# Sparse-attention scores of a trunk layer: 64-row query and key slices in place of zero-padded 128-row ones

## The chip, the cores and the metric

The kernel runs on one core of one Trainium2 chip. The metric is device time in microseconds (us) of one execution. TensorE (PE in the rows, PEld for its weight loads), VectorE (DVE), ScalarE (ACT), GpSimd (POOL) and the DMA queues run side by side and wait for each other by semaphores. TensorE's clock has two levels here, 1.2 and 2.4 GHz; the profile gives the granted share of full speed (PEclk).

## The reference, cut to what matters

One transformer-like layer for 1024 prompt tokens and 32 sample tokens (with 128 cached positions): a sparse attention A and a forgetting attention B side by side, an output projection, a cross-attention into 256 memory tokens, and an expert mixer. Everything is float32. The change touches attention A alone:

```python
def dsa_attention(q, qi, wi, k_all, v_all, ki_all, q_pos, k_pos, topk):
    ...                                  # an indexer picks topk keys for each query
    qg = q_b.reshape(b, tb, DSA_KV_HEADS, DSA_HEADS // DSA_KV_HEADS, HEAD_DIM)
    logits = jnp.einsum('btgrd,btkgd->btgrk', qg, kg).astype(jnp.float32) * (HEAD_DIM ** -0.5)
    logits = jnp.where(valid[:, :, None, None, :], logits, -jnp.inf)
    p = jax.nn.softmax(logits, axis=-1).astype(vg.dtype)
    o = jnp.einsum('btgrk,btkgd->btgrd', p, vg)
```

There are 8 query heads of 64 channels and 2 key heads of 64 channels. The first 16 channels of each query and key head are rotated by their position (`rope_partial`).

## The kernel before, in words

`mix_inputs` computes the keys, values and index scores of both attentions. `attention_pairs` then runs twice, first with `fox=True` (attention B), then with `fox=False` (attention A); in the profile the tiles of the second call begin with `d_`. The second call is the stage of the change. It is followed by `memory_and_mixer` and the expert stages, which need its result.

In the stage a loop `j` of four passes takes two query heads at a time. The host has ordered the heads so that the two heads of a pass belong to the two different key heads: head `e=0` lies in partitions 0 to 63 of the projected queries, head `e=1` in partitions 64 to 127, and the key tile `ka` (`k` in the code) holds key head 0 in partitions 0 to 63 and key head 1 in 64 to 127, for all 1184 key positions.

Each pass runs in this order:

- TensorE projects the queries: 3 column groups (`NG`) of 352 tokens, 8 matmuls each (L638), which ScalarE copies to `raw` with the scale (L772). TensorE multiplies `raw` by a constant matrix for the rotation (L698).
- VectorE combines, per column group, the rotated part times the sines (L843) and `raw` times the cosines (L844), and adds the two (L849). The sum goes into `q`, which has a plane for each head: head `e` is written to its 64 partitions of plane `e`, in an instruction of its own. The other 64 partitions of each plane were set to zero before the first pass (L817).
- TensorE waits until all three groups are there (`roped`, L700), and then works through 18 units `u` = (token tile `t`, head `e`): 8 prompt tiles of 128 tokens and one sample tile of 32. `scores` (L642) computes the logits of a unit in PSUM, in chunks of up to 512 keys: a float32 matmul of query plane `e` with all 128 partitions of the keys (L661; the zero half takes the other key head out), and after it, added into the same PSUM columns, a bf16 matmul of a 128x128 identity with the mask of the picked keys (L662). Tile `t` sees 128(t+1) keys, so tiles 0 to 3 have one chunk and tiles 4 to 7 two. A float32 matmul is recorded as two passes, each with its own weight load.
- The scores run two units ahead. In the loop over `u`, TensorE issues `scores(u + 2)`, then the transposes of the probabilities of unit `u` (L731), then the value matmuls of unit `u-1` (L711), and after those of an even unit the transpose of the finished output tile before (L676). VectorE takes the row maxima (L859), ScalarE the exponentials (L782) and the copies of the transposes (L797).

All queues are in program order and nothing is planned at run time. The index scores of `mix_inputs` (L389) are matmuls on 64 partitions, taken from either half by turns (`r = HD * (h % 2)`), and stand between projections on 128 partitions (L403).

Of the kernel before, what the change touches and what calls it, by code (L numbers as in the profile page):

```python
# [10 lines left out]
ALU = mybir.AluOpType  # L11
AX = mybir.AxisListType

P = 128
# [3 lines left out]
NT = T_P + T_S  # L18
# [3 lines left out]
HD = 64  # L22
# [26 lines left out]
def rows_of(t):  # L49
    return P if t < QT - 1 else T_S  # L50

def q_cols(t):

    return slice(t * P, t * P + rows_of(t))
# [497 lines left out]
def attention_pairs(nc, sem, dram, keep, fox):  # L553
# [3 lines left out]
    with ExitStack() as ctx:  # L557
        def sb(name, shape, dt=F32):
            return ctx.enter_context(nc.sbuf_tensor(f"{tag}_{name}", shape, dt))
# [7 lines left out]
        w = sb("w", [P, 2 if fox else 1, KD, P])  # L567

        q = sb("q", [P, 2, NT])  # L570
        k = sb("k", [P, 2, NK]) if fox else keep["ka"]
        raw = None if fox else sb("raw", [P, NT])
        tmp = None if fox else sb("tmp", [P, TG])
        tmp2 = None if fox else sb("tmp2", [P, TG])
# [54 lines left out]
        @block.tensor  # L629
        def _(pe):  # L630
            pe.sem_inc(p_ready, 1)
            pe.sem_inc(qk_ready, 1)
            pe.sem_inc(x_ready, 2)
            pe.sem_inc(pt_ready, 1)

            def project(j, r, wi, g):
                for kk in range(KD):
                    mm = pe.matmul(s_ps[:, r % 4, 0:TG], w[:, wi, kk, :], xn[:, kk, g * TG:(g + 1) * TG],  # L638
                                   start=(kk == 0), stop=(kk == KD - 1))
                mm.then_inc(p_ready, 1)  # L640

            def scores(j, u):  # L642
                t, e = UNITS[u]
                M = rows_of(t)
                first, count = key_cols(t)
                pe.wait_ge(p_exp, j * NU + u + 1)
                settled(t)
                for a in range(0, count, 512):
                    n = min(512, count - a)
                    dst = s_ps[0:M, 2 * (u % 2) + a // 512, 0:n]  # L650
                    last = a + n == count
                    if fox:
                        mm = pe.matmul(dst, q[0:104, e, q_cols(t)], k[0:104, e, first + a:first + a + n],
                                       start=True, stop=not last)
                        if last:

                            m = min(P, M)
                            mm = pe.matmul(dst[:, n - m:n], keep["identb"][0:M, 0:M], keep["causal"][0:M, 0:m],
                                           start=False, stop=True)
                    else:  # L660
                        pe.matmul(dst, q[:, e, q_cols(t)], k[:, first + a:first + a + n], start=True, stop=False)  # L661
                        mm = pe.matmul(dst, keep["identb"][0:M, 0:M],  # L662
                                       mb[0:M, MB_OFF[t] + a:MB_OFF[t] + a + n], start=False, stop=True)
                mm.then_inc(qk_ready, 1)

            def settled(t):

                if t == QT - 1:
                    pe.sem_inc(passed, 1)

            def head_out(j, t):
                M = rows_of(t)
                pe.wait_ge(o_normed, j * NU + 2 * t + 4)
                pe.wait_ge(x_copied, j * QT + t + 1)
                settled(t)
                pe.transpose(x_ps[:, 0:M], opair[0:M, t % 2, :], ident[0:M, 0:M]).then_inc(x_ready, 1)  # L676

            with pe.Fori(0, 4) as j:
                pe.wait_ge(w_ready, (j + 1) * 16)
                pe.wait_ge(p_exp, j * NU + 2)  # L680
                if fox:
                    for r in range(6):
                        if r == 3:
                            pe.wait_ge(k_loaded, (j + 1) * 48)
                        if r >= 4:
                            pe.wait_ge(p_copied, j * copies + r - 3)
                        project(j, r, r // 3, r % 3)
                    pe.wait_ge(p_copied, (j + 1) * copies)
                    pe.wait_ge(bh_ready, j * 2 + 4)
                else:  # L690
                    for g in range(NG):
                        project(j, g, 0, g)
                    for g in range(NG):
                        pe.wait_ge(p_copied, j * copies + g + 1)
                        if g == 2:
                            pe.wait_ge(p_copied, j * copies + 2)
                        bank = (3, 0, 1)[g]
                        pe.matmul(s_ps[:, bank, 0:TG], con[:, C_ROT:C_ROT + P], raw[:, g * TG:(g + 1) * TG],  # L698
                                  start=True, stop=True).then_inc(p_ready, 1)
                    pe.wait_ge(roped, (j + 1) * NG)  # L700
                def values(u):
                    t, e = UNITS[u]
                    M, nb = rows_of(t), len(key_blocks(t))
                    pe.wait_ge(o_normed, j * NU + u + 1)
                    if e == 1:
                        pe.wait_ge(x_copied, j * QT + t + 1)
                    pe.wait_ge(pt_copied, j * NGRP + GROUPS_TO[u + 1] + 2)
                    for i, (b, _) in enumerate(key_blocks(t)):

                        vc = (j * 2 + e) * HD if fox else 512 + e * HD  # L710
                        mm = pe.matmul(o_ps[0:M, u % 2, 0:HD], pt[:, u % 2, i, 0:M],  # L711
                                       vnat[:, b, bass.ds(vc, HD)], start=(i == 0), stop=(i == nb - 1))
                    mm.then_inc(pv_ready, 1)
                    if e == 0 and t >= 1:
                        head_out(j, t - 1)

                scores(j, 0)
                scores(j, 1)
                group = 0  # L720
                for u, (t, e) in enumerate(UNITS):
                    M = rows_of(t)
                    if u + 2 < NU:
                        scores(j, u + 2)
                    pe.wait_ge(p_exp, j * NU + u + 3)
                    n = 0
                    for blocks in groups_of(t):
                        pe.wait_ge(pt_copied, j * NGRP + group + 1)
                        settled(t)
                        for i, (b, kw) in enumerate(blocks):  # L730
                            mm = pe.transpose(t_ps[0:kw, group % 2, i, 0:M],  # L731
                                              pr[0:M, u % 2, P * n:P * n + kw], ident[0:M, 0:M])
                            n += 1
                        mm.then_inc(pt_ready, 1)
                        group += 1
                    if u >= 1:
                        values(u - 1)
                values(NU - 1)
                head_out(j, QT - 1)
# [70 lines left out]
        def _(dve):  # L810
# [1 line left out]
            dve.sem_inc(x_copied, 1)  # L812
            dve.sem_inc(pv_ready, 2)
            dve.sem_inc(o_inv, 2)
            if not fox:
                for e in range(2):
                    dve.memset(q[(1 - e) * HD:(2 - e) * HD, e, :], 0.0)  # L817
            if fox:
                dve.sem_inc(store, 16)
                dve.sem_inc(dropped, 6)  # L820
# [9 lines left out]
            with dve.Fori(0, 4) as j:  # L830
                if fox:
                    for e in range(2):

                        dve.wait_ge(pv_ready, j * NU + 2)
                        dve.tensor_scalar(k[64:104, e, :], gb[64:104, :],
                                          con[64:104, bass.ds(j * 2 + (C_SEL + e), 1)],
                                          None, ALU.mult).then_inc(bh_ready, 1)
                else:
                    for g in range(NG):
                        cols = slice(g * TG, (g + 1) * TG)  # L840
                        bank = (3, 0, 1)[g]
                        dve.wait_ge(p_ready, j * NP_ + g + 5)
                        dve.tensor_tensor(tmp[:, :], s_ps[:, bank, 0:TG], sin[:, cols], ALU.mult).then_inc(rsin, 1)  # L843
                        dve.tensor_tensor(tmp2[:, :], raw[:, cols], cos[:, cols], ALU.mult).then_inc(rcos, 1)  # L844
                        dve.wait_ge(rsin, j * NG + g + 1)
                        dve.wait_ge(rcos, j * NG + g + 1)
                        for e in range(2):
                            half = slice(e * HD, (e + 1) * HD)
                            op = dve.tensor_tensor(q[half, e, cols], tmp[half, :], tmp2[half, :], ALU.add)  # L849
                        op.then_inc(roped, 1)  # L850
                        dve.wait_ge(roped, j * NG + g + 1)

                def row_max(u):
# [37 lines left out]
                for u, (t, e) in enumerate(UNITS):  # L891
                    M = rows_of(t)
# [1457 lines left out]
```

## Time and profile before

| what | value |
|---|---|
| median of 3 runs | 4332.17 us (4315.04 to 4334.81) |
| the profiled execution | 4332.17 us, its span 4330.2 us |
| TensorE busy (matmul) | 3850.3 us (89%) |
| VectorE, ScalarE, GpSimd busy | 2510.2, 994.3, 1605.3 us |
| mean granted TensorE clock | 0.943 |

The span is the time from the first to the last instruction of the profiled execution; 2.0 us of its own time lie outside. A line of the profile such as `L661 PE MATMUL d_s_ps<-ka,d_q 128*128 128x512 f32` gives the source line, the engine, the operation, the tiles written and read, for a matmul the weights as rows*columns, and the shape of the moving operand.

In the rows further down, a line of a timeline holds: start in us, busy time in us, engine, source line, operation, tiles written<-read, shapes, count of merged instructions, and in brackets the idle time of the engine before it and what ended it. A line of a window table holds: stretch, length, then busy us and (count) of PE, PEld, DVE, ACT and POOL, then the granted clock as a share, the DMA share and GB/s. The ends of matmuls are modelled: how long one holds the array is read from the distance between starts, not from its duration.

### The profile page before, as it was taken

The numbers are of one execution on the slowest core, as the hardware profiler recorded it, in microseconds if no ns is written. First come the engines' busy times: TensorE is split into PE (matmuls) and PEld (weight loads), VectorE is DVE, ScalarE is ACT, GpSimd is POOL, SyncE is SP. The second block draws the span as 40 slices with busy tenths as digits, with TensorE's granted clock in tenths as the row PEclk, the third lists the DMA queues.
The fourth block names the chain that finished last, engine by engine and source line by source line (L and its number), as shares of the span: only waits on it lengthen the run. The fifth ranks groups of instructions, "written<-read, shape, count | busy, mean of one in ns | idle before, by whom it ended". The sixth has DMA issues, their size and how long they took to land. (4 is left out here: it accounts for less than half of the span.)

```text
span 4330.2 us, 62083 instructions
## 1 busy us (share of the span) xinstructions
PE 3850.3 (89%) x22801; PEld 3187.6 (74%) x22817; DVE 2510.2 (58%) x6016; ACT 994.3 (23%) x1840; POOL 1605.3 (37%) x1134
## 2 busy tenths in 40 slices
PE   7978888898999989799999989788389999999996
PEld 4545566665567689799999989766278888888885
DVE  3678884330124142489999989899344444444444
ACT  1113333340012010322222222233122211211121
POOL 0000000000000023377777778645355555555551
PEclk9789998899999999999999999899799999999998
DMA  2001000003110022388989899779877887787772
GB/s 101 10 35 32 16 7 10 10 0 142 53 37 22 29 109 84 126 328 329 329 328 338 319 383 357 303 272 378 285 282 277 305 291 286 272 291 284 281 277 97
DMA packets 333629, 835.26 MB, mean 193 GB/s; under 512 B 28512, under 2 KB 130664, under 8 KB 331344
## 3 DMA queue, kind: packets, MB, share of 16 engines
q0 software_dynamic: 119808, 436.26, 26.8%
q1 hardware_dynamic: 210128, 371.19, 24.5%
q10 hardware_dynamic: 3456, 24.66, 1.4%
q8 instruction: 148, 2.42, 0.2%
q14 instruction: 89, 0.73, 0.0%
HBM read 722.65 MB, written 109.36 MB: 192 GB/s over the span
## 5 line engine op out<-in xcount | busy, mean ns | idle before, releaser
L2052 PEld LDWEIGHTS e_y_ps<-e_wh,e_vh 128*128 128x128 f32 x6144 | 918.1, 191 | 181.2 <-issue 101.4
L2052 PE MATMUL e_y_ps<-e_wh,e_vh 128*128 128x320 f32 x6144 | 953.2, 315 | 101.0 <-DVE e_wh L2148 63.9
L1321 PE MATMUL h_ps<-xd,h_uh 128*128 128x320 f32 x6144 | 925.0, 312 | 3.5 <-POOL h_uh L1309 3.2
L1321 PEld LDWEIGHTS h_ps<-xd,h_uh 128*128 128x128 f32 x6144 | 915.9, 190 | 7.5 <-POOL h_uh L1309 6.7
L1204 POOL CAST q_wh<-q_w 128x1024 fp32r<-128x1024 f32 x16 | 18.5, 1157 | 1651.3 <-DMA q_w<-in_w_pq 1545.3
L2182 DVE TENSOR_TENSOR oT<-e_y_ps,oT 128x320 f32<-128x320 f32 x512 | 231.8, 486 | 607.9 <-PE e_y_ps L2052 510.2
L1592 DVE CUSTOM_DVE_ANT_0 oT<-oT,r_row_ps 128x1024 f32<-128x1024 f32 x416 | 490.6, 1216 | 120.3 <-DMA oT<-in_u,eid 104.6
L2107 POOL TENSOR_TENSOR e_vh<-e_v,e_vh 128x1024 fp32r<-128x1024 f32 x128 | 318.7, 2491 | 441.2 <-ACT e_vh L2076 440.0
L1561 POOL DMA_INDIRECT oT<-in_u,eid x416 | 411.0, 988 | 122.8 <-issue 94.6
L1309 POOL TENSOR_TENSOR h_uh<-h_u,h_uh 128x1024 fp32r<-128x1024 f32 x128 | 327.4, 2558 | 184.9 <-ACT h_uh L1305 176.4
L197 PE MATMUL m_ps<-oT,m_w 128*128 128x352 f32 x1152 | 345.7, 463 | 20.9 <-DVEq L203 20.3
L1782 POOL DMA_INDIRECT e_rows<-in_v,idt x320 | 321.2, 1004 | 91.7 <-issue 76.1
L197 PEld LDWEIGHTS m_ps<-oT,m_w 128*128 128x128 f32 x1152 | 220.8, 192 | 144.8 <-DVEq L203 21.7
L1332 ACT ACTIVATE h_hid<-h_ps 128x320 f32<-128x320 f32 x256 | 111.2, 437 | 628.5 <-PE h_ps L1321 487.0
L2078 ACT ACTIVATE e_wh<-e_hid 128x640 fp32r<-128x640 f32 x128 | 94.3, 737 | 621.7 <-DVE e_hid L2143 601.1
L1872 PE MATMUL g_ps<-g_hot 128*128 128x128 f32 x1280 | 176.7, 287 | 52.5 <-DVE g_hot L1914 50.9
L1872 PEld LDWEIGHTS g_ps<-g_hot 128*128 128x128 f32 x1280 | 154.2, 193 | 90.9 <-DVE g_hot L1914 66.6
L1231 PE MATMUL q_ps<-q_xh,q_wh 128*128 128x352 f32 x1152 | 185.7, 324 | 11.3 <-POOL q_wh L1206 11.3
L1231 PEld LDWEIGHTS q_ps<-q_xh,q_wh 128*128 128x128 f32 x1152 | 185.4, 190 | 11.8 <-issue 11.8
L1782 POOL DMA_INDIRECT oT<-in_v,idt x96 | 148.3, 1545 | 112.8 <-PE z_ps L1815 90.4
L1914 DVE TENSOR_SCALAR g_hot<-con,routes 128x128 f32<-128x128 f32 x640 | 177.6, 346 | 0.0
L2076 ACT ACTIVATE e_vh<-e_v 128x1024 fp32r<-128x1024 f32 x128 | 134.1, 1047 | 178.7 <-PE e_y_ps L2052 131.5
(271 smaller groups left out, 4824.9 us busy)
## 6 DMA issues: line engine op xcount, KB each, us to landing
h_u<-in_ut SPq DMA_DIRECT2D x128, 512.0 KB
e_v<-in_v SPq DMA_DIRECT2D x128, 512.0 KB
s_hid<-h_hid SPq DMA_DIRECT2D x128, 320.0 KB
s_gate<-g_stage SPq DMA_DIRECT2D x5, 8192.0 KB
e_gate<-s_gate SPq DMA_DIRECT2D x128, 320.0 KB
e_hid<-s_hid SPq DMA_DIRECT2D x128, 320.0 KB
s_pq<-q_out ACTq DMA_DIRECT2D x16, 528.0 KB, 2.7
q_w<-in_w_pq SPq DMA_DIRECT2D x16, 512.0 KB, 3.3
```

Source lines behind the costliest of these rows:

```text
L197: mm = pe.matmul(self.ps[:, b * n + g, 0:c], self.wbuf[:, b, k, :], self.src[:, k, a:a + c], start=(k == 0), stop=(k == KD - 1))
L1231: mm = pe.matmul(ps[:, b, g, 0:TG], wh[:, b, hw, k * P:(k + 1) * P], xh[:, hx, k, g * TG:(g + 1) * TG], start=(k == 0 and n == 0), stop=(k ...
L1309: pool.tensor_tensor(self.uh[:, n % 2, LO, :], self.u[:, n % 2], self.uh[:, n % 2, HI, :].bitcast(F32), ALU.subtract).then_inc(self.split_ ...
L1321: mm = pe.matmul(self.ps[:, bank % 3, 0:TD], self.uh[:, n % 2, a, k * P:(k + 1) * P], self.xd[:, b, k, g * TD:(g + 1) * TD], start=(k == 0 ...
L1561: pool.indirect_dma_start(out=rows[:, n % N_ROW, :], out_offset=None, in_=dram["u"], in_offset=bass.IndirectOffsetOnAxis(ap=eid[:, n:n + 1 ...
L1592: dve.tensor_tensor_reduce(out=rows[:, d % N_ROW, :], in0=rows[:, d % N_ROW, :], in1=row_flat, scale=1.0, scalar=0.0, op0=ALU.mult, op1=AL ...
L1782: pool.indirect_dma_start(out=buffer, out_offset=None, in_=self.rows_dram, in_offset=bass.IndirectOffsetOnAxis(ap=self.idt[:, col:col + 1] ...
L1872: mm = pe.matmul(ps[:, q % 4, x, :], hot2[:, q % 4, x, :], hot1[:, q % 4, x, :], start=True, stop=True)
L1914: op = dve.tensor_scalar(hot1[:, g, x, :], iota, routes[:, 0, tok], routes[:, 2, tok], ALU.is_equal, ALU.mult)
L2052: mm = pe.matmul(y_ps[:, o, 0:TD], vh[:, n % SLOT, a, m * P:(m + 1) * P], wh[:, n % SLOT, b, g * TD:(g + 1) * TD], start=(c == 0 and e == ...
L2107: pool.tensor_tensor(vh[:, n % SLOT, LO, :], v[:, n % 2, :], vh[:, n % SLOT, HI, :].bitcast(F32), ALU.subtract).then_inc(v_split, 1)
L2182: dve.tensor_tensor(y[:, m, cols], y_ps[:, o % 4, 0:TD], y[:, m, cols], ALU.add).then_inc(y_added, 1)
```

## The change

The query tile of attention A loses its second plane: `q` is `[P, NT]`, the two heads lie in their own halves of the partitions, and one addition over 128 partitions writes both. The zeroing of the unused halves goes. The score matmul takes only the 64 partitions of its head, from the queries and from the keys. The mask matmul stays as it is. Attention B keeps its two planes.

```diff
--- before.py
+++ after.py
@@ -567,7 +567,7 @@
         w = sb("w", [P, 2 if fox else 1, KD, P])
 
 
-        q = sb("q", [P, 2, NT])
+        q = sb("q", [P, 2, NT]) if fox else sb("q", [P, NT])
         k = sb("k", [P, 2, NK]) if fox else keep["ka"]
         raw = None if fox else sb("raw", [P, NT])
         tmp = None if fox else sb("tmp", [P, TG])
@@ -641,7 +641,7 @@
 
             def scores(j, u):
                 t, e = UNITS[u]
-                M = rows_of(t)
+                M, r = rows_of(t), HD * e
                 first, count = key_cols(t)
                 pe.wait_ge(p_exp, j * NU + u + 1)
                 settled(t)
@@ -658,7 +658,8 @@
                             mm = pe.matmul(dst[:, n - m:n], keep["identb"][0:M, 0:M], keep["causal"][0:M, 0:m],
                                            start=False, stop=True)
                     else:
-                        pe.matmul(dst, q[:, e, q_cols(t)], k[:, first + a:first + a + n], start=True, stop=False)
+                        pe.matmul(dst, q[r:r + HD, q_cols(t)], k[r:r + HD, first + a:first + a + n],
+                                  start=True, stop=False)
                         mm = pe.matmul(dst, keep["identb"][0:M, 0:M],
                                        mb[0:M, MB_OFF[t] + a:MB_OFF[t] + a + n], start=False, stop=True)
                 mm.then_inc(qk_ready, 1)
@@ -812,9 +813,6 @@
             dve.sem_inc(x_copied, 1)
             dve.sem_inc(pv_ready, 2)
             dve.sem_inc(o_inv, 2)
-            if not fox:
-                for e in range(2):
-                    dve.memset(q[(1 - e) * HD:(2 - e) * HD, e, :], 0.0)
             if fox:
                 dve.sem_inc(store, 16)
                 dve.sem_inc(dropped, 6)
@@ -844,10 +842,7 @@
                         dve.tensor_tensor(tmp2[:, :], raw[:, cols], cos[:, cols], ALU.mult).then_inc(rcos, 1)
                         dve.wait_ge(rsin, j * NG + g + 1)
                         dve.wait_ge(rcos, j * NG + g + 1)
-                        for e in range(2):
-                            half = slice(e * HD, (e + 1) * HD)
-                            op = dve.tensor_tensor(q[half, e, cols], tmp[half, :], tmp2[half, :], ALU.add)
-                        op.then_inc(roped, 1)
+                        dve.tensor_tensor(q[:, cols], tmp[:, :], tmp2[:, :], ALU.add).then_inc(roped, 1)
                         dve.wait_ge(roped, j * NG + g + 1)
 
                 def row_max(u):
```

## Rows read from the trace of the kernel before

**Rows 1.** Windows: the whole stage, and the dense part of its first pass.
```profile
680.00:984.00 304.00, 270.55 (x1460) 195.51 (x1476) 101.52 (x265) 112.74 (x304) 0.00 (x0) 0.92 0.02 6
709.70:752.00 42.30, 41.99 (x272) 31.85 (x274) 16.84 (x45) 24.13 (x60) 0.00 (x0) 1.00 0.00 1
```

**Rows 2.** Timeline, full clock: a transpose, a score chunk, its mask.
```profile
728.51 0.28 PE L676 MATMUL d_o_ps<-con,d_opair 128*128 128x128 f32 x1
...
728.62 1.02 PE L661 MATMUL d_s_ps<-ka,d_q 128*128 128x512 f32 x2
...
729.06 0.10 PEld L662 LDWEIGHTS d_s_ps<-mbf,identb 128*128 128x128 bf16 x1 [0.24 <-issue]
...
729.48 0.38 PE L662 MATMUL d_s_ps<-mbf,identb 128*128 128x512 bf16 x1
```

**Rows 3.** Timeline, TensorE alone: value matmuls, then a score chunk and its mask.
```profile
724.78 0.61 PE L711 MATMUL d_o_ps<-vnat,d_pt 128*128 128x64 f32 x4
725.23 1.08 PE L661 MATMUL d_s_ps<-ka,d_q 128*128 128x512 f32 x2
726.14 0.38 PE L662 MATMUL d_s_ps<-mbf,identb 128*128 128x512 bf16 x1
```

**Rows 4.** Timeline of the second pass, from the rotation to the first score.
```profile
773.89 0.53 DVE L843 TENSOR_TENSOR d_tmp<-d_s_ps,cs 128x352 f32<-128x352 f32 x1 [17.54 <-PE d_s_ps L698]
...
774.96 1.05 DVE L849 TENSOR_TENSOR d_q<-d_tmp 64x352 f32<-64x352 f32 x2
...
776.13 0.52 DVE L843 TENSOR_TENSOR d_tmp<-d_s_ps,cs 128x352 f32<-128x352 f32 x1
...
780.62 0.79 PE L661 MATMUL d_s_ps<-ka,d_q 128*128 128x128 f32 x2 [5.58 <-DVE d_q L849]
```

**Rows 5.** Line L849 on VectorE: count, duration in ns (min/median/max), start times.
```profile
L849 DVE TENSOR_TENSOR d_q<-d_tmp x24: 517/520/523, 699.6 to 930.0; 64x352 f32<-64x352 f32 x24
```

**Rows 6.** Timeline, start of the stage: zeroing and first projection.
```profile
679.37 0.94 DVE L817 MEMSET d_q<- 64x1056 f32 x1 [0.26 <-issue]
...
681.23 2.12 PE L638 MATMUL d_s_ps<-xn,d_w 128*128 128x352 f32 x3 [6.72 <-DMA d_w<-in_w_aq]
```

**Rows 7.** Timeline, index stage, full clock: changes between 128 and 64 rows.
```profile
186.88 0.28 PE L403 MATMUL a_ps<-a_wv,xn 128*128 128x128 f32 x1
...
187.09 0.29 PEld L389 LDWEIGHTS a_ps<-a_kidx,a_qi 64*128 64x128 f32 x2
...
187.62 0.19 PEld L389 LDWEIGHTS a_ps<-a_kidx,a_qi 64*128 64x128 f32 x1 [0.24 <-issue]
...
191.42 0.38 PE L389 MATMUL a_ps<-a_kidx,a_qi 64*128 64x256 f32 x1
191.73 0.30 PEld L403 LDWEIGHTS a_ps<-a_wv,xn 128*128 128x128 f32 x2 [0.33 <-issue]
...
192.26 0.19 PEld L403 LDWEIGHTS a_ps<-a_wv,xn 128*128 128x128 f32 x1 [0.24 <-issue]
```

**Rows 8.** Weight loads of L661 and L662: ns (min/median/max), start times, forms.
```profile
L661 PEld LDWEIGHTS d_s_ps<-ka,d_q x208: 106/192/338, 705.3 to 975.1; 128*128 128x128 f32 x96, 128*32 128x32 f32 x8
...
L662 PEld LDWEIGHTS d_s_ps<-mbf,identb x104: 87/98/152, 705.7 to 975.4; 128*128 128x128 bf16 x96, 32*32 32x32 bf16 x8
```

**Rows 9.** Timeline: such a change at half clock.
```profile
162.90 1.06 PE L389 MATMUL a_ps<-a_kidx,a_qi 64*128 64x512 f32 x1
...
163.89 0.50 PEld L403 LDWEIGHTS a_ps<-a_wv,xn 128*128 128x128 f32 x2 [1.50 <-issue]
...
164.91 0.34 PEld L403 LDWEIGHTS a_ps<-a_wv,xn 128*128 128x128 f32 x1 [0.52 <-issue]
```

**Rows 10.** Windows: half-clock stretches at the score starts of passes one and two.
```profile
702.84:709.65 6.81, 3.89 (x13) 2.73 (x14) 3.25 (x9) 1.28 (x6) 0.00 (x0) 0.50 0.01 2
777.93:788.16 10.23, 7.08 (x24) 5.04 (x24) 4.81 (x14) 2.67 (x11) 0.00 (x0) 0.50 0.00 0
```

**Rows 11.** Timeline: eight 64-row index matmuls from alternating halves.
```profile
187.09 2.20 PE L389 MATMUL a_ps<-a_kidx,a_qi 64*128 64x512 f32 x8
```

## The prediction

> **What bounds the kernel now.** I read the page first, then the windows of the one stage that the change touches, then its timelines down to single matmuls, and last a stage with the instruction that the change brings in. The stage of attention A lasts from 680 to 984 us, and TensorE is busy for 270.6 of its 304 us [rows 1]. In the dense part of the first pass it is busy for 41.99 of 42.30 us with the clock fully granted, while VectorE and ScalarE are idle for half of it or more [rows 1]. So from about the fifth unit of each pass TensorE's own order of work is the path, and whatever is put between two of its matmuls is paid in full. The next stage needs the result of this one, so it moves the end of the kernel by as much.
>
> The distances between starts tell what a chunk costs. The transpose at 728.51 is followed by the score chunk after 0.11 us, the mask's weight load starts with the chunk's second pass at 729.06 (0.44 after the first pass), and the mask matmul at 729.48 comes 0.42 later [rows 2]. That is 512 columns in about 0.43 us, or 0.84 ns a column, with no gap between float32 scores and bf16 mask: each load lies under the matmul before it. Behind value matmuls a little is exposed. The last of the four there starts at 725.12 (724.78 and three steps of 0.112, my reading of the row), its 64 columns take 0.05, the scores start at 725.23, and their two passes take 0.91 instead of 0.86 until the mask at 726.14 [rows 3]. So 0.06 + 0.05 = 0.11 to 0.12 us are already lost in front of such a chunk.
>
> Before the first score of a pass the path is VectorE's. In the second pass the group of four combining instructions that starts at 773.89 is followed by the next at 776.13, so a group takes 2.24 us, of which the two additions take 1.05; TensorE waits 5.58 us for the third group [rows 4].
>
> **The change, part by part.** *The addition.* 24 additions of 64x352, 520 ns each [rows 5], become 12 of 128x352. The multiplications beside them already work on 128x352 and take 0.52 to 0.53 us [rows 4], so the width costs nothing and each group loses one addition of 1.05/2 = 0.53 us. All three groups run one behind the other after the rotations, so the whole of it is on the path: 12 x 0.53 = 6.3 us gained.
>
> *The zeroing.* Two fills of 0.94 us go. The second starts at 679.37 and ends at 680.31, while the first projection starts at 681.23 and had waited for its weights [rows 6]. The weights' DMA hides them: nothing gained. Were that cover gone they would have cost at most 1.9 us, once.
>
> *The score matmul.* Its count and its columns stay, and a pass is paid by columns, so halving its rows shortens nothing. What changes is its neighbours. The mask, the transposes and the value matmuls use all 128 rows, the scores now 64. The trace shows what such a change costs in the index stage. From 128 to 64 rows: the last 128-row matmul starts at 186.88 and its 128 columns take 0.11, so the array is free at 186.99, but the next load starts only at 187.09, 0.10 later. The matmul's second pass starts at 187.62, 0.53 after the first, where 0.43 is usual: 0.10 more, since the load was not hidden [rows 7]. From 64 to 128 rows: 191.42 plus 0.21 for 256 columns is 191.63, the load starts at 191.73, again 0.10 later, and the second pass 0.53 after the first [rows 7]. Three more undisturbed changes at full clock show the same 0.09 to 0.10. A change thus costs 0.095 us of empty array and then the bare load, 0.105 for float32: 0.20 together.
>
> In front of the scores (64 rows in): of the units 4 to 15 of a pass, five follow an output transpose (no loss now, so + 0.19), seven follow value matmuls (0.20 less the 0.115 already lost, + 0.09), and the eight second chunks follow their own first mask (+ 0.20). That is 5 x 0.19 + 7 x 0.09 + 8 x 0.20 = 3.18 us a pass.
>
> Behind the scores (128 rows in, the mask): 0.095 of empty array, and the mask's load. No row shows a bare 128x128 bf16 load. Bound from below: a record of it lasts 98 ns, one of float32 192 [rows 8]; the float32 load was exposed for 105, so 98 - (192 - 105) leaves about 0.01. Bound from above: the float32 load's 0.105. I take 0.015, since both records are of the same kind and differ just by what is loaded. So 0.11 a chunk, for the 20 chunks of units 4 to 15: 2.2 us a pass. Fast weight load, which the Trainium skill gives to 128 weights of a type other than float32 (TensorE: Matmul & The Clock Gate, Weight-path perf modes), would also make the mask's load the short one; an estimate by its four parallel parts is a quarter of 0.105, 0.026, and the sum would be 1.1 us higher.
>
> Units 0 to 3 run at half clock and partly wait for ScalarE. A change there is dearer: 162.90 and twice 0.43 for 512 columns is 163.76, the load starts at 163.89 (0.13), the second pass at 164.91, 1.02 after it instead of 0.86 (0.16) [rows 9]. On the path are the mask of unit 0 (everything waits for its maxima), the mask of unit 2, and both changes of unit 3. Into the mask it is 0.13 and a load of about 0.03, into the scores 0.13 + 0.16: 3 x 0.16 + 0.29 = 0.8 us. The others fall into waits.
>
> The sample tile (units 16, 17) has 32 query columns and a 32x32 mask; its shapes differ from its neighbours' before as after. Nothing.
>
> Sum: 4 x (3.18 + 2.2 + 0.8) = 24.7 us paid, 6.3 gained, 18.4 net. Against the profiled execution's own 4332.2 us (2.0 of it outside the span), which is also the median of the three runs, that gives 4350.6; I say 4351.
>
> *The clock.* At the score starts the clock is at its lower level, 1.2 GHz, after TensorE's wait, with 3.89 us of matmuls in the first pass and 7.08 in the second (the third and fourth are as the second) [rows 10]. The wait gets 1.6 us shorter. If the clock then stayed up, at most half of these 25 us would come back, 12.5. If it rises at the same moment as before, the 1.6 us come at half clock and give back up to 0.8 a pass, 3 in all. Neither is in the sum.
>
> **The rivals.**
> - *The clock stays up at the score starts.* Half of the bound above, 6 to 12 us, comes back: 4339 to 4345. For it: the wait falls from 5.6 to 4.0 us. Against: units 0 to 3 leave TensorE waiting too.
> - *The mask's load is fully exposed* (the other side of the bound: clearly slower). 24 chunks x 4 x 0.09 = 8.6 more: 4350.6 + 8.6 = 4359. From 0.035 more a chunk it leaves no change behind. Against it stand the two durations of [rows 8].
> - *The low clock lasts longer*, by the 3 us above, and changes cost more while it lasts: 4355 to 4360.
> - *No switch is paid* (the other side of the sum: not slower). Scores and mask share a PSUM bank and follow each other without a break now; were bf16 behind float32 free of the emptying, or were it hidden, only the addition would count: 4332.2 - 6.3 = 4326. The sign turns once less than a quarter of the 24.7 us is paid. Against it stand all five undisturbed changes in the index stage, though both of their sides are float32.
> - *The two halves work side by side* (the other side, faster). Eight 64-row index matmuls from alternating halves are over in 2.20 us, their modelled ends included, though their 4 x 512 and 4 x 256 columns would take 2.58 in a row [rows 11]. Here a pass has 9216 score columns twice, 15.5 us, 62 in all; full overlap of the two heads would save half of that, 31. But between the scores of two heads stand a mask and, from unit 3 on, transposes and values, so I price it at half of the 31, with the addition gained and no price for the changes: 4332.2 - 15.5 - 6.3 = 4310.4. It turns the forecast into a gain once the overlap saves more than 18.4 us. The Trainium skill promises up to twofold for 64 rows (TensorEngine Tiling (Array Packing), Theoretical Speedup); this needs both halves at once, and the 128-row mask stands between them.
>
> **How the numbers follow.** A measurement of this kernel can tell about 0.5% from no change, 21.7 us: above 4353.9 is slower, below 4310.5 faster. The forecast as summed has 0.54, of which a fourth lies above the bound, since 40 changes a pass, dearer or cheaper by 10 ns each, move it by 1.6 us, and the units at half clock by as much. Clock up 0.13, bare mask load 0.13, longer low clock 0.09, no switch paid 0.08, side by side 0.03. Slower: 0.14 + 0.13 + 0.08 = 0.35. Faster: 0.03 and 0.02 for scatter. The rest, 0.60, is no change. The range goes from just above the case without a price to just above the bare load, 4334 to 4362; the forecast's own is 4344 to 4357.
>
> **What would show it.** In the profile of the changed kernel, the distance from a score chunk's second pass to its mask should grow from 0.42 to about 0.53 us for 512 columns. The load of a score chunk should start 0.10 after the end of the columns before it, and the second pass 0.53 after the first. Line L849's successor should show 12 additions of about 520 ns and the groups 1.7 us apart. TensorE's wait before the first score should fall to about 4.0 us. A pass, first score to last value matmul, should be 6 us longer. The prediction is wrong if the mask follows the scores without a gap, if its load takes 0.1 in the open, or if the half-clock stretches vanish or grow.

## The result: slower by 3.0%, and the profile after

| | before | after |
|---|---|---|
| median | 4332.17 us | 4459.31 us (4448.57 to 4465.77, 3 runs) |
| ratio to before | | 1.0302, 95% interval 1.025 to 1.0354 |
| span of the profiled execution | 4330.2 us | 4442.2 us |
| mean granted TensorE clock | 0.943 | 0.915 |
| first projection of the stage to the first matmul of the next (L197) | 681.2 to 1002.3: 321.1 us | 682.3 to 1150.6: 468.3 us |

The forecast was 4351 us, within 4334 to 4362. The stage alone became 147 us longer and ended 148 us later; the span grew by 112 us, so in the two profiled executions the later stages gave 36 us back. Two profiled executions of one and the same kernel of this study, the one with paired scores below, had spans of 4324.5 and 4297.2 us, and were within 0.3 us of each other at the end of this stage (1000.2 and 1000.5). So the later stages can differ by some 27 us by themselves, and lengths of the stage tell more than spans. What the rest of the 36 us is, was not looked into.

The page of the kernel after shows where to look at once. Each digit stands for a fortieth of the span, the first line is TensorE's busy share, the second its granted clock, both in tenths:

```profile
PE   7988888999899998989999999988749999999996
...
PEclk9789995666899999999999999999979999999998
```

TensorE is as busy as before, and from the seventh to the tenth slice (666 to 1111 us) its clock is at five or six tenths. The window table of the kernel after, with the columns of [rows 1], for the stage, the unit loop of the first pass, and the end of that pass:

```profile
680.00:1115.00 435.00, 404.33 (x1350) 250.46 (x1365) 90.50 (x237) 105.68 (x284) 0.00 (x0) 0.63 0.02 5
705.00:783.00 78.00, 75.80 (x212) 44.53 (x217) 16.34 (x42) 20.36 (x54) 0.00 (x0) 0.50 0.00 1
783.50:796.50 13.00, 11.61 (x98) 9.99 (x97) 2.75 (x12) 5.63 (x18) 0.00 (x0) 1.00 0.01 2
```

The first row answers to the first of [rows 1], where the mean clock was 0.92. Before, the dense part ran at 1.00. Now it runs at 0.50, that is 1.2 GHz, for 78 us without a break although TensorE is busy for 75.8 of them, and comes up only in the last units of the pass. The other three passes do the same (818 to 889, 930 to 1009, 1043 to 1114). From first score to next projection the first three passes take 91.8, 88.1 and 91.9 us, where they took 51.8, 53.2 and 53.2.

The timeline of the kernel after, TensorE and its loads, inside the first pass; it answers to [rows 2]:

```profile
737.08 0.42 PE L677 MATMUL d_o_ps<-con,d_opair 128*128 128x128 f32 x1
737.43 0.50 PEld L661 LDWEIGHTS d_s_ps<-ka,d_q 64*128 64x128 f32 x2 [0.22 <-issue]
737.43 2.07 PE L661 MATMUL d_s_ps<-ka,d_q 64*128 64x512 f32 x2
739.43 0.10 PEld L663 LDWEIGHTS d_s_ps<-mbf,identb 128*128 128x128 bf16 x1 [1.50 <-issue]
739.97 0.50 PEld L661 LDWEIGHTS d_s_ps<-ka,d_q 64*128 64x128 f32 x2 [0.43 <-issue]
```

A 512-column chunk, from its load to the load of its mask, takes 2.00 us; from the first pass's start to the mask was 0.86 in [rows 2]. Each column costs twice as much, and the emptied array comes on top: the transpose at 737.08 and 0.21 for its 128 columns make 737.29, the load starts 0.14 later.

And where the clock is up, near the end of the fourth pass:

```profile
1115.15 0.29 PEld L661 LDWEIGHTS d_s_ps<-ka,d_q 64*128 64x128 f32 x2
1115.15 1.12 PE L661 MATMUL d_s_ps<-ka,d_q 64*128 64x512 f32 x2
1116.20 0.10 PEld L663 LDWEIGHTS d_s_ps<-mbf,identb 128*128 128x128 bf16 x1 [0.76 <-issue]
1116.53 0.29 PEld L661 LDWEIGHTS d_s_ps<-ka,d_q 64*128 64x128 f32 x2 [0.23 <-issue]
1116.53 1.12 PE L661 MATMUL d_s_ps<-ka,d_q 64*128 64x512 f32 x2 [0.25 <-issue]
1117.06 0.59 PE L661 MATMUL d_s_ps<-ka,d_q 64*128 64x512 f32 x1
1117.58 0.10 PEld L663 LDWEIGHTS d_s_ps<-mbf,identb 128*128 128x128 bf16 x1 [0.76 <-issue]
1117.58 0.39 PE L663 MATMUL d_s_ps<-mbf,identb 128*128 128x512 bf16 x1
```

The line at 1117.06 is the second pass of the chunk before it, shown by itself. It starts 0.53 after the load, so 0.10 is the bare load. Two passes of 512 columns need 0.86, and the mask's load starts 1.05 after the scores' load, so the other 0.09 is the emptied array. The mask matmul follows its load within 0.01. From one score load to the next, a chunk with its mask takes 1.38. Before, the next chunk started 1.08 after the one at 728.62 in [rows 2], by the line that follows there:

```profile
729.70 0.81 PE L661 MATMUL d_s_ps<-ka,d_q 128*128 128x384 f32 x2
```

That is 0.30 more, against the 0.20 + 0.11 of the prediction.

VectorE's additions before the scores of the second pass, which answer to [rows 4]; the last row is TensorE's first score:

```profile
813.84 0.53 DVE L841 TENSOR_TENSOR d_tmp<-d_s_ps,cs 128x352 f32<-128x352 f32 x1 [17.54 <-PE d_s_ps L699]
...
814.90 0.53 DVE L845 TENSOR_TENSOR d_q<-d_tmp 128x352 f32<-128x352 f32 x1
815.55 0.53 DVE L841 TENSOR_TENSOR d_tmp<-d_s_ps,cs 128x352 f32<-128x352 f32 x1
```

```profile
818.98 0.79 PE L661 MATMUL d_s_ps<-ka,d_q 64*128 64x128 f32 x2 [4.00 <-DVE d_q L845]
```

A group takes 1.71 us instead of 2.24, an addition 0.53, and TensorE waits 4.00 us instead of 5.58.

### The profile page after: what moved, and what is told of

It reads as the page before. It is cut to its first block and busy times, and to the rows that moved or that the text cites. A ratio compares the mean times of both kernels' runs of the same rounds, so it can differ in the third digit from the quotient of the medians.

```text
span 4442.2 us, 62069 instructions
## 1 busy us (share of the span) xinstructions
PE 3993.2 (90%) x22801; PEld 3250.3 (73%) x22817; DVE 2497.6 (56%) x6002; ACT 993.6 (22%) x1840; POOL 1586.9 (36%) x1134
## 5 line engine op out<-in xcount | busy, mean ns | idle before, releaser
L197 PE MATMUL m_ps<-oT,m_w 128*128 128x352 f32 x1152 | 345.7, 463 | 20.7 <-DVEq L203 20.1
L197 PEld LDWEIGHTS m_ps<-oT,m_w 128*128 128x128 f32 x1152 | 220.8, 192 | 144.8 <-DVEq L203 21.6
L661 PE MATMUL d_s_ps<-ka,d_q 64*128 64x512 f32 (+4 forms) x208 | 157.8, 858 | 21.9 <-DVE d_q L845 16.0
L2138 DVE TENSOR_TENSOR e_hid<-e_hid,e_gate 128x640 f32<-128x640 f32 x128 | 154.4, 1206 | 37.4 <-DMA e_hid<-s_hid 37.3
```

What stands on the lines that cost most here:

```text
L197: mm = pe.matmul(self.ps[:, b * n + g, 0:c], self.wbuf[:, b, k, :], self.src[:, k, a:a + c], start=(k == 0), stop=(k == KD - 1))
```

## The experiments

Each kernel was timed against the kernel before on the same chip, so ratios can be compared between rows of the table, and medians only roughly. "Stage" is the distance from the first projection of the stage to the first matmul of the next one in the profiled execution, 321.1 us before.

| kernel | ratio to before (95%) | median us | stage us | mean clock |
|---|---|---|---|---|
| 64-row scores alone | 1.0332 (1.0298 to 1.0367) | 4469.05 | 466.6 | 0.914 |
| single query plane, padded keys | 0.9997 (0.9983 to 1.0012) | 4321.34 | 317.0 | 0.942 |
| 72-row scores, no gaps | 1.0214 (1.0186 to 1.0242) | 4415.04 | 410.0 | 0.923 |
| changes of rows alone | 1.0082 (1.0065 to 1.01) | 4363.32 | 354.4 | 0.941 |
| 65-row scores, no gaps | 1.0218 (1.0191 to 1.0244) | 4420.45 | 422.3 | 0.920 |
| 96-row scores, no gaps | 1.0007 (0.9997 to 1.0018) | 4330.69 | 321.1 | 0.944 |
| 64-row scores in pairs | 0.9989 (0.9976 to 1.0002) | 4326.41 | 319.7 | 0.940 |
| the same, pairs issued earlier | 1.0003 (0.9985 to 1.002) | 4316.87 | 320.8 | 0.941 |

### Which part of the change takes the clock down?

The score matmul alone, on top of the kernel before:

```diff
-                        pe.matmul(dst, q[:, e, q_cols(t)], k[:, first + a:first + a + n], start=True, stop=False)
+                        r = HD * e
+                        pe.matmul(dst, q[r:r + HD, e, q_cols(t)], k[r:r + HD, first + a:first + a + n],
+                                  start=True, stop=False)
```

> Only the score matmul takes 64 rows; the query planes, their zeroing and the two half-width additions per group stay as in the kernel before. Theory A, rows: TensorE's clock does not come up while much of its work is done on 64 of 128 rows. Then the stage runs at half clock as in the changed kernel, and the time is that of the changed kernel plus the 6 us of the additions: 4455 to 4475. Theory B, gaps: the emptied array between matmuls keeps the clock down; the same time. Theory C, the earlier score start after one addition less is what leaves the clock down: then this run keeps the clock of the kernel before (0.94) and takes only the 25 us of the mode changes: about 4357.

Measured: 1.0332, 4469.05 us, inside the 4455 to 4475 of theories A and B, and the same picture as after the full change. The window table of the first pass of this kernel:

```profile
702.00:784.00 82.00, 76.73 (x217) 45.46 (x222) 19.57 (x48) 21.23 (x55) 0.00 (x0) 0.50 0.01 3
```

The other half of the change, with the padding moved from the queries to the keys, so that the scores stay on 128 rows:

```diff
+        kz = None if fox else sb("kz", [P, 2, NK])
...
+            if not fox:
+                for e in range(2):
+                    dve.memset(kz[(1 - e) * HD:(2 - e) * HD, e, :], 0.0)
+                    dve.tensor_copy(kz[e * HD:(e + 1) * HD, e, :], k[e * HD:(e + 1) * HD, :])
...
-                        pe.matmul(dst, q[r:r + HD, q_cols(t)], k[r:r + HD, first + a:first + a + n],
-                                  start=True, stop=False)
+                        pe.matmul(dst, q[:, q_cols(t)], kz[:, e, first + a:first + a + n],
+                                  start=True, stop=False)
```

> The rest of the change alone: one query plane and one addition of 128x352 per group, but 128-row scores, for which the keys of each head get a plane of their own with the other half zero, made once at the start of the stage. Theories A and B: clock as before (0.94), and 6.3 us less than before for the 12 additions: 4326, ratio 0.9985. Theory C: clock near 0.915 and 4420 to 4450.

Measured: 0.9997, clock 0.942, stage 4.1 us shorter. Theory C falls: the earlier start of the scores does not take the clock down, the 64-row scores do. The 6.3 us of the additions did not arrive in full. That the additions are done sooner shows: TensorE waits about 4.0 us before each first score. From projection to first score the four passes took 21.7, 21.9, 22.5 and 22.5 us, against 24.1, 23.5, 21.8 and 21.8 before: the first two passes gained, while the third and fourth had a half-clock stretch in their projections (829 to 835 and 904 to 910 us) that the kernel before had not.

### Gaps or rows?

Both theories left explain a busy TensorE at half clock. The first kernel separates them from one side: full 128-row scores, with the changes of rows put in by a tiny matmul. (dst[:, 0:16] is overwritten by the scores.)

```diff
+                        pe.matmul(dst[:, 0:16], keep["identb"][0:HD, 0:M], keep["identb"][0:HD, 0:16],
+                                  start=True, stop=True)
                         pe.matmul(dst, q[:, e, q_cols(t)], k[:, first + a:first + a + n], start=True, stop=False)
```

> The kernel before with full 128-row scores, and in front of each score chunk a bf16 matmul of 64 rows and 16 columns into the same PSUM columns, which the scores then overwrite: two changes of rows in each chunk without 64-row scores. Theory A, rows: the clock stays as before (0.94) and the changes alone are paid, 104 chunks x (0.11 into the small one, 0.02, 0.20 out of it) less what was exposed before: 4352 to 4366. Theory B, gaps: the unit loop stays at half clock, 4430 to 4480, clock near 0.915. Both together: part of the loop at half clock, 4370 to 4420.

Measured: 1.0082, 4363.32 us, inside the 4352 to 4366 of theory A. The dense parts of its first two unit loops:

```profile
713.00:765.00 52.00, 49.71 (x314) 36.03 (x317) 17.27 (x47) 24.33 (x63) 0.00 (x0) 0.99 0.00 1
798.00:846.00 48.00, 47.17 (x298) 34.34 (x301) 15.59 (x41) 22.53 (x56) 0.00 (x0) 1.00 0.00 0
```

The gaps are there and are paid (the stage is 33 us longer), and the clock stays up once it has risen; the half-clock stretches at the two score starts last 10 and 14 us instead of 7 and 10. TensorE even has more idle time here, 2.3 of 52 us, than at half clock in the changed kernel, 2.2 of 78. Theory B falls as the main cause. The two changes of a chunk both stand in front of the scores here, and not one on each side of them.

From the other side, fewer rows, but more than 64, which need no change between them and the mask. These kernels leave out channels of head 1, so they tell of time alone:

```diff
-                        pe.matmul(dst, q[:, e, q_cols(t)], k[:, first + a:first + a + n], start=True, stop=False)
+                        pe.matmul(dst, q[0:72, e, q_cols(t)], k[0:72, first + a:first + a + n],
+                                  start=True, stop=False)
```

> The kernel before with the scores on rows 0 to 71 of each query plane and of the keys. It leaves out most of head 1's channels in the scores. 72 rows follow 128-row matmuls without a change, as 104 did in attention B, so there are no gaps. Theory A in the form that each row counts: half clock through the unit loop, 4410 to 4450. Theory B, and theory A in the form that the 64-row mode is what counts: no difference from before, 4326 to 4338, clock 0.94.

and with `0:65` and `0:96` in place of `0:72`:

> The kernel before with the scores on rows 0 to 64 of each query plane and of the keys, one row more than 64; it leaves out nearly all of head 1's channels. No change of rows, so no gap. Theory A, each row counts: slower than with 72 rows, 4415 to 4445, the half-clock stretch of each pass as long as there or longer. If a fixed part of the loop is lost as soon as fewer than 128 rows work: the same 4415 as with 72 rows.

> The same with rows 0 to 95; it leaves out half of head 1's channels. Theory A, each row counts: between before and 72 rows, 4326 to 4370. If anything under 128 rows loses the clock: about 4415. If there is a step between 72 and 96: 4326 to 4332.

Measured: 1.0214, 1.0218 and 1.0007. With 72 rows the first pass had its clock back after 41 us, with 65 rows after 64, with 96 rows after 10 (7 before). The window tables of the first pass, 72 rows first, then 65, then 96; below the first two stands another pass of the same kernel:

```profile
704.00:745.00 41.00, 37.50 (x118) 26.08 (x121) 12.22 (x34) 12.06 (x35) 0.00 (x0) 0.50 0.00 1
745.00:775.00 30.00, 28.11 (x195) 22.02 (x196) 9.34 (x26) 14.52 (x38) 0.00 (x0) 1.00 0.00 1
...
889.00:953.00 64.00, 60.65 (x191) 42.36 (x194) 16.99 (x43) 18.60 (x50) 0.00 (x0) 0.50 0.00 0
```

```profile
703.00:767.00 64.00, 60.40 (x189) 42.10 (x193) 17.03 (x44) 18.34 (x50) 0.00 (x0) 0.50 0.00 1
767.00:784.00 17.00, 16.08 (x123) 13.30 (x122) 4.16 (x16) 7.96 (x23) 0.00 (x0) 0.99 0.00 1
...
809.00:849.00 40.00, 38.09 (x121) 26.68 (x124) 11.41 (x32) 12.27 (x36) 0.00 (x0) 0.50 0.00 0
```

```profile
714.00:757.00 43.00, 42.44 (x278) 32.64 (x282) 15.91 (x43) 23.43 (x59) 0.00 (x0) 1.00 0.00 1
```

The first pass alone would mislead about 72 against 65 rows. Over the four passes the clock stays down for about 41, 40, 64 and 63 us with 72 rows, and for 64, 40, 64 and 64 us with 65: both lengths occur in both kernels. So these runs show a difference between 72 and 96 rows, and none between 65 and 72 that stands clear of this.

Theory A stands: the same matmuls, as many, as long, with no gap between them, are held at half clock for 40 to 64 us of a pass when they use 65 or 72 of the rows, and for 10 us, about as long as before, with 96. In the kernel before half of the query rows were zeros, which did not hurt; what counts is the rows that the instruction uses. One thing goes along with the row count in these three kernels: the units of head 1 have only 1, 8 or 32 rows of queries that are not zero. That this plays no part was not tried by itself; but the kernel with 64-row scores alone has the 64 real rows of the kernel before in every unit, and loses the clock. That there is no gap shows in the timeline of the kernel with 65 rows, inside its half-clock stretch:

```profile
733.99 1.91 PE L661 MATMUL d_s_ps<-ka,d_q 65*128 65x512 f32 x2
734.84 0.15 PEld L663 LDWEIGHTS d_s_ps<-mbf,identb 128*128 128x128 bf16 x1 [0.52 <-issue]
...
736.12 1.06 PE L661 MATMUL d_s_ps<-ka,d_q 65*128 65x256 f32 x2 [0.22 <-issue]
```

A pass of 512 columns takes 0.85 (the mask's load starts with the second one). Between the starts of the two chunks lie two such passes and the mask's 512 columns, at half clock 2 x 0.85 + 0.43 = 2.13 us, and 2.13 is the distance. (The mask's own record is missing here, hence the idle time in brackets.) The stages with 65 and 72 rows are 12.3 us apart, which is what 23 us more at half clock in one pass give; the medians differ by 5 us.

### Both halves at work

If the rows at work are what counts, 64-row matmuls should keep the clock when both halves work at once. The scores of both heads of a tile are issued chunk by chunk in alternating halves, and all their masks after them:

```diff
+            def both_scores(j, t):
...
+                pe.wait_ge(p_exp, j * NU + 2 * t + 2)
...
+                for a, n in chunks:
+                    for e in range(2):
+                        r = HD * e
+                        pe.matmul(s_ps[0:M, 2 * e + a // 512, 0:n], q[r:r + HD, q_cols(t)],
+                                  k[r:r + HD, first + a:first + a + n], start=True, stop=False)
...
                     if u >= 1:
                         values(u - 1)
+                    if not fox and e == 0 and t + 1 < QT:
+                        both_scores(j, t + 1)
```

> The changed kernel with the scores of both heads of a token tile issued next to each other, chunk by chunk in alternating halves, and the four (or two) masks behind them: one change of rows into the scores and one out per tile instead of two or four each, and the halves can run side by side. Theory A, rows: side by side the array works on all 128 rows, the clock comes up, the scores take about half their time: 4332 - 6 - up to 31 + 4 x 8 x 0.3 us of changes, 4305 to 4325. If the clock counts the rows of one instruction, or the halves don't overlap: half clock in the loop, 4420 to 4450, less than the changed kernel only by the changes saved.

Measured: 0.9989 (0.9976 to 1.0002), clock 0.940. The repeat had a median of 4312.27 us in 12 runs beside 4319.83 of the kernel before, and is on record with the same ratio and interval. A window of the first pass, and the timeline of one tile with 896 keys, from this kernel:

```profile
714.00:755.00 41.00, 37.24 (x276) 29.07 (x278) 13.89 (x40) 20.95 (x58) 0.00 (x0) 0.99 0.00 1
```

```profile
731.42 1.77 PE L682 MATMUL d_s_ps<-ka,d_q 64*128 64x512 f32 x8
...
733.12 0.49 PEld L686 LDWEIGHTS d_s_ps<-mbf,identb 128*128 128x128 bf16 x4 [0.55 <-issue]
...
733.73 0.74 PEld L753 LDWEIGHTS d_t_ps<-con,d_p 128*128 128x128 f32 x6
...
736.63 0.98 PE L753 MATMUL d_t_ps<-con,d_p 128*128 128x128 f32 x7 [0.52 <-ACT d_pt L821]
```

Eight passes of 512 and 384 columns, 3584 in sum and 3.0 us in a row by the 0.84 ns of [rows 2], are over in 1.70 (731.42 to 733.12), the bare load and the emptying included: the halves run side by side. The clock is up. So the changed idea is as fast as the kernel before, but not the 7 to 27 us faster that theory A had promised. Most of the saved time of the scores turned into waits, the largest of them for ScalarE: TensorE is busy for 37.2 of 41 us there, where it was almost without a gap before [rows 1], since the next tile's maxima now come late (the last row: 0.52 us for the copies). An estimate: full overlap saves 7.7 us a pass, a quarter of the 31; changes of rows at eight tiles take back some 2.4 and the waits 3.8, which leaves 1.5. The unit loops of the second and third pass took 52.6 us instead of 53.2, and the projections of the third and fourth had half-clock stretches as with the padded keys.

In pairs TensorE also spends less of its time in 64-row matmuls. Whether it is the rows at work at one moment that keep the clock, or that smaller share of time, these runs do not tell apart.

The expectation for the repeat, which was measured beside the next kernel:

> The kernel with paired scores once more beside it, so that the two orders are compared on one chip: 4320 to 4330, ratio to before 0.998 to 1.000, clock 0.94.

The next kernel issues the pair ahead of `values(u - 1)`:

```diff
+                    if not fox and e == 0 and t + 1 < QT:
+                        both_scores(j, t + 1)
                     if u >= 1:
                         values(u - 1)
-                    if not fox and e == 0 and t + 1 < QT:
-                        both_scores(j, t + 1)
```

> As the kernel with paired scores, but the pair for the next tile is issued before the value matmuls of the unit before, not behind them. With the pairs TensorE now waits in each tile for ScalarE's exponentials and copies (about 0.5 to 0.7 us a tile), since the maxima of the next tile come late. Theory A as it stands now (clock up, scores halved, the saving lost to that wait): about half of the 4 x 8 x 0.6 us comes back, 4306 to 4320, ratio 0.995 to 0.998. Rival: the pair waits for the second exponential instead, and nothing changes: 4322 to 4330.

Measured: 1.0003 (0.9985 to 1.002), stage 320.8 us. The ratio is not the 0.995 to 0.998 of theory A, so the rival holds. (In us the medians of both kernels lie lower than expected, since the kernel before had 4319.83 on that chip.) The waits of TensorE in the first pass, 714 to 754 us, show where the gain went; the first two lines are from the first order, the third from this one, and the columns are us in total, times, longest:

```profile
PE d_t_ps L753 <- ACT d_pt L821: 1.6, 3, 0.7
PE d_t_ps L753 <- ACT d_p L806: 0.7, 2, 0.4
...
PE d_s_ps L682 <- ACT d_p L806: 4.1, 6, 0.8
```

The pair now waits for the second exponential (L806), as the rival had it. The wait only moved, and no version of this study is clearly faster than the kernel before.

## Why the prediction was wrong, point by point

- *TensorE's order of work is the path, and each added gap is paid.* Right. The changes of rows alone made the stage 33 us longer and the kernel 0.8%. One reading beside it was too strong: ScalarE was busy for 24.13 of the 42.30 us [rows 1], so it was idle for 43% of them and not for half or more; in the paired kernel it is what TensorE waits for.
- *A change costs 0.095 us of emptied array and the bare load.* Right at full clock, in the changed kernel itself: 0.30 us a chunk with its mask. The mask's load is short in the open, so the rival with the exposed load falls: its matmul starts within 0.01 of it. The Trainium skill says that a change of the tiling mode drains TensorE (TensorEngine Tiling (Array Packing), Key Properties). The trace agrees, with the 0.09 us above; it was weighed at the right size, and it was not what decided. The prediction's estimate of 0.026 for that load took a quarter. What the Trainium skill says of bf16 weights is that fast weight load reads two at a time (TensorE: Matmul & The Clock Gate, Weight-path perf modes), which would make the estimate half of 0.105, 0.05; the measured 0.01 is below both.
- *The additions and the zeroing.* The sizes were right (1.71 us a group, 4.00 us of wait). The zeroing was hidden: without it the first projection started at 682.3 instead of 681.2. That the additions are on the path in full was half right: with padded keys the stage was 4.1 us shorter and not 6.3, and that the missing 2 us went to other half-clock stretches is read from one pair of profiles.
- *The scores' columns stay, "so halving its rows shortens nothing", and the clock.* This is the step that failed. I took the granted clock of the dense part, 1.00 in [rows 1], as given, and let only the wait ahead of the scores move it, by at most 12.5 us down and 3 up. The number of rows was treated as free. It is not: 65-row scores without a gap made the stage 101 us longer (422.3 against 321.1), gaps without missing rows 33, both together 145.5 in the kernel with 64-row scores alone. The 11 us between 101 + 33 and 145.5 could be dearer gaps at half clock: two changes take 0.29 + 0.16 us by the prediction's own figures instead of 0.31, and 96 chunks times 0.14 is 13. That is an estimate, and a single pass that gets its clock back 23 us sooner or later moves the stage by as much. The prediction's own list of signs ends with the half-clock stretches growing, and this sign came.
- *"The clock stays up at the score starts"* did not happen. *"The low clock lasts longer"* was a rival with 0.09, and its direction was right. Its mechanism (the 1.6 us) and its size (3 us) were not: the low clock lasted 71 to 79 us a pass instead of 7 to 10.
- *"No switch is paid"*: wrong, as the 0.30 us a chunk in the changed kernel and the 33 us of the changes of rows alone show. *"Side by side"*: wrong for this change, as the mask stands between the halves; with the masks moved behind the pair the overlap is there, and most of its gain went to waits for ScalarE.

A stretch of the kernel before, in the index stage, could have raised the question. I had read its matmuls ahead of the prediction, but not this window:

```profile
204.50:213.50 9.00, 8.69 (x16) 4.07 (x16) 8.51 (x13) 3.56 (x6) 0.00 (x0) 0.50 0.09 36
```

Sixteen 64-row matmuls fill 8.69 of 9 us, and the clock stays at 0.50. This alone proves nothing: a wait stands ahead of them, the stretch is no longer than the 7 to 10 us at half clock at the score starts, and their halves alternate, so that they are partly side by side. But it is dense 64-row work at half clock, and it asked for a rival of its own. What the clock's rule is, beyond these row counts and this loop, the runs do not settle. Nor was it tried whether the order of masks and scores could save the clock in other ways than pairs.

## What to carry to other kernels

Fewer rows make no matmul shorter, and they can cost the clock: before slicing a zero-padded operand down to half of the array's rows in a loop that TensorE bounds, read the granted clock of a stretch that already does dense work on so few rows, and make "the clock does not come up" a rival priced at twice the busy time. Where a half must be used, issue both halves next to each other and keep full-height matmuls out from between them. Padding with zeros is the simple choice here: the pairs were no faster (0.9989, 0.9976 to 1.0002), the plain slices 3.0% slower, and it does not matter which operand carries the zeros (0.9997).

## What was not expected of the hardware

- With the same instructions in the same order, scores on 65, 72, 96 and 128 rows gave ratios of 1.0218, 1.0214, 1.0007 and 1: from the first score of a pass on, the first two ran at 1.2 GHz for 40 to 64 us, the last two for 7 to 10.
- Zeros in the unused rows did not lower the clock: both kernels with padding, of queries or of keys, had a mean of 0.94.
- Alternating halves overlap nearly fully for float32: 3584 columns in 1.70 us, where they take 3.0 in a row.
